# Second layer normalisation of a decoder layer moved onto TensorE: tiles transposed unnormalised, mean and offset added in the PSUM bank

## The diff under test

Each finished tile of the second sum is scaled by g in place during the down projection (ScalarE). The rows of g and b are loaded, split into high and low parts and kept on four groups of 32 partitions. The raw tiles are transposed into a PSUM bank without closing it; one more product of 128 partitions and 512 columns adds to that bank minus the mean times g, and the deviation times b, both split into two parts. The deviation is transposed too, its reciprocal is taken per token, and ScalarE and VectorE multiply by it while they copy a bank out. The eight sample columns are packed so that one bank holds all their rows. The stores are nine blocks of 512 columns.

```diff
--- before.py
+++ after.py
@@ -201,6 +201,7 @@
             ("skip_weights_lo", 2 * KT * P), ("ffn_scratch", 2144))
         NW = N + 2
         gy_hi, gy_lo = overlay(("skip_x_and_hidden", KT * N + 6 * N), ("scaled_sums_hi", KT * NW), ("scaled_sums_lo", KT * NW))
+        norm_rows, norm_stats = overlay(("skip_to_h_lo", 31064), ("norm_rows", D), ("skip6", 13 * N - D), ("norm_stats", 2 * N))
         work = sb("work", 42000)
 
         def cutter(tensor, start, end):
@@ -311,6 +312,13 @@
         h_tmp = [work[:, 14320 + N * j:14320 + N * (j + 1)] for j in range(4)]
         w_cols = [small[:, 64 + 2 * j:66 + 2 * j] for j in range(2)]
         zero = small[:, 68:69]
+        row_marks, row_sign, rstd_cols = small[:, 70:72], small[:, 72:73], small[:, 76:79]
+        raw_rows = [late_par[:, 512 * g:512 * g + 512] for g in range(3)] + [work[:, 41216:41728]]
+        gb_rows = [norm_rows[:, 512 * g:512 * g + 512].bitcast(F32R) for g in range(4)]
+        y_packed = work[:, 34232:34360]
+        std_packed = work[:, 34360:34360 + 4 * B]
+        new_stats, stats = norm_stats[:, 0:P], norm_stats[:, N:2 * N]
+        Y_CHUNKS = [(0, 0, 2), (0, 1, 3), (0, 2, 4), (1, 0, 1), (0, 3, 0), (1, 1, 7), (2, None, 6), (1, 2, 2), (1, 3, 3)]
 
         def sems(*names):
             return [sem(n) for n in names]
...
@@ -604,19 +616,26 @@
                 if o == 1:
                     store_up(FT // UP_PAIRS - 1, UP_PAIRS)
             store_up(FT // UP_PAIRS, 1)
-            with sp.Fori(1, KT // 4) as i:
+            with sp.Fori(1, KT // 4 - 1) as i:
                 for o in range(12):
                     load_down(i, o)
-            big3 = big[:, 0:2 * D].rearrange("p (c d) -> p c d", c=2)
-            for g in range(4):
-                cols = slice(512 * g, 512 * g + 512)
-                sp.wait_ge(yt_act, g + 1)
-                sp.wait_ge(yt_dve, 2 * g + 1)
-                sp.dma_start(out["y_prompt"].rearrange("(c p) d -> p c d", p=P)[:, :, cols], big3[:, :, cols]
-                             ).then_inc(y_stored, 16)
-                sp.wait_ge(yt_dve, 2 * g + 2)
-                sp.dma_start(out["y_sample"][:, cols], big[0:B, 2 * D + 512 * g:2 * D + 512 * g + 512]).then_inc(y_stored, 16)
-            sp.wait_ge(y_stored, 8 * 16)
+            sp.wait_ge(rows_zero, 2)
+            for first, name in ((0, "ln2_g"), (32, "ln2_g"), (64, "ln2_b"), (96, "ln2_b")):
+                for dst, c0 in ((late_par[first:first + 2, 0:1536], 0), (work[first:first + 2, 41216:41728], 1536)):
+                    cols = dst.shape[1]
+                    sp.dma_start(dst, a[name][:, c0:c0 + cols].to_broadcast([2, cols])).then_inc(rows_in2, 16)
+            for o in range(12):
+                load_down(KT // 4 - 1, o)
+            for n, (c, g, _) in enumerate(Y_CHUNKS):
+                sp.wait_ge(*((yt_dve if n % 2 else yt_act), n // 2 + 1))
+                rows = big[:, 512 * n:512 * n + 512]
+                if c < 2:
+                    sp.dma_start(out["y_prompt"][c * P:(c + 1) * P, 512 * g:512 * g + 512], rows).then_inc(y_stored, 16)
+                else:
+                    for g in range(4):
+                        sp.dma_start(out["y_sample"][:, 512 * g:512 * g + 512], rows[B * g:B * g + B]
+                                     ).then_inc(y_stored, 16)
+            sp.wait_ge(y_stored, 12 * 16)
 
             sp.wait_ge(k_stored, H * 16)
             sp.wait_ge(v_stored, H * 16)
@@ -698,10 +717,21 @@
                 cols = slice(k * N, (k + 1) * N)
                 pool.tensor_tensor(h_lo[:, cols].bitcast(F32R), h_tmp[k % 4], h_hi[:, cols], ALU.subtract).then_inc(h_ready, 1)
 
-            pool.wait_ge(mean_copied, 2)
-            for g in (0, 1):
-                pool.tensor_tensor(groups[g], groups[g], mean_y[1].unsqueeze(1).to_broadcast([P, 4, N]), ALU.subtract
-                                   ).then_inc(cent_ready, 1)
+            pool.wait_ge(zv_read, LN_BASE[1] + 9)
+            pool.memset(late_par[:, 0:1536], 0.0).then_inc(rows_zero, 1)
+            pool.memset(work[:, 41216:41728], 0.0).then_inc(rows_zero, 1)
+            pool.wait_ge(zv_read, LN_BASE[1] + KT)
+            pool.memset(norm_stats[:, 0:5 * 4 * B], 0.0).then_inc(stats_zero, 1)
+            pool.wait_ge(yg_ready, KT)
+            pool.tensor_copy(y_packed.rearrange("p (k g b) -> p k g b", k=4, g=4),
+                             x3[:, :, T:N].rearrange("p (g k) b -> p k g b", k=4)).then_inc(packed, 1)
+            pool.wait_ge(std_ready, 2)
+            pool.tensor_copy(std_packed.rearrange("p (g b) -> p g b", g=4), std_sb[1][:, T:N].unsqueeze(1).to_broadcast([P, 4, B])
+                             ).then_inc(packed, 1)
+            pool.wait_ge(stats_ready, 2)
+            pool.wait_ge(stats_zero, 1)
+            pool.tensor_copy(norm_stats[:, 0:5 * 4 * B].rearrange("p (g c) -> p g c", g=4)[:, :, 0:B].bitcast(F32R),
+                             stats[:, T:N].unsqueeze(1).to_broadcast([P, 4, B])).then_inc(new_ready, 1)
 
 
         @block.tensor
@@ -1204,15 +1234,49 @@
                 if n == 1:
                     mean_of_first(1, down_base)
             statistics(1)
-            for g in range(4):
-                for c in range(3):
-                    if g > 1:
-                        pe.wait_ge(*((yt_act, g - 1), (yt_dve, 2 * g - 3), (yt_dve, 2 * g - 2))[c])
-                    for k in range(4):
-                        pe.wait_ge(h_ready, KT + 4 * g + k + 1)
-                        tile = xtile(4 * g + k)[:, c * P:min(N, (c + 1) * P)]
-                        last = transpose(bank[2 * c + g % 2][0:tile.shape[1], k * P:(k + 1) * P], tile)
-                    last.then_inc(yt_done, 1)
+
+            def turned(dst, src, first):
+                return pe.matmul(dst, src, ident[:, :], is_transpose=True, start=first, stop=False)
+
+            def rows_of(n):
+                c, g, b = Y_CHUNKS[n]
+                if n > 6:
+                    pe.wait_ge(yt_dve if n % 2 == 0 else yt_act, 1)
+                for k in range(4):
+                    if c < 2:
+                        pe.wait_ge(yg_ready, 4 * g + k + 1)
+                        turned(bank[b][:, k * P:(k + 1) * P], xtile(4 * g + k)[:, c * P:(c + 1) * P], k == 0)
+                    else:
+                        pe.wait_ge(packed, 1)
+                        turned(bank[b][0:4 * B, k * P:(k + 1) * P], y_packed[:, 4 * B * k:4 * B * (k + 1)], k == 0)
+
+            def normal_part(n):
+                c, g, b = Y_CHUNKS[n]
+                if c < 2:
+                    last = pe.matmul(bank[b][:, :], stats[:, c * P:(c + 1) * P].bitcast(F32R), gb_rows[g], start=False, stop=True)
+                else:
+                    pe.wait_ge(new_ready, 1)
+                    for g in range(4):
+                        last = pe.matmul(bank[b][0:4 * B, :], new_stats[:, 4 * B * g:4 * B * g + 4 * B].bitcast(F32R), gb_rows[g],
+                                         start=False, stop=g == 3)
+                last.then_inc(yt_done, 1)
+
+            pe.wait_ge(zv_read, LN_BASE[1] + KT)
+            for n in range(5):
+                rows_of(n)
+            pe.wait_ge(std_ready, 2)
+            pe.wait_ge(var_ready, 2)
+            for c in range(2):
+                transpose(bank[5][:, c * P:(c + 1) * P], std_sb[1][:, c * P:(c + 1) * P])
+            pe.wait_ge(packed, 2)
+            transpose(bank[5][0:4 * B, 2 * P:3 * P], std_packed).then_inc(rstd_tr, 1)
+            pe.wait_ge(rows_ready, 4)
+            pe.wait_ge(stats_ready, 2)
+            for n in range(5):
+                normal_part(n)
+            for n in range(5, len(Y_CHUNKS)):
+                rows_of(n)
+                normal_part(n)
 
 
         @block.scalar
@@ -1528,7 +1592,11 @@
                 act.wait_ge(mean_done, ln + 1)
                 act.wait_ge(sq_used, (KT - 2) * (ln + 1))
                 act.activation(mean_sq[ln], bank[7][:, 0:N], ACT.Square).then_inc(msq_ready, 1)
-                copy(mean_y[ln], bank[7][:, 0:N], 1.0 if ln else -1.0).then_inc(mean_copied, 1)
+                if ln:
+                    scaled_y(KT - 1)
+                    copy(stats[0:64].bitcast(F32R), bank[7][0:64, 0:N], -1.0).then_inc(stats_hi, 1)
+                else:
+                    copy(mean_y[ln], bank[7][:, 0:N], -1.0).then_inc(mean_copied, 1)
                 act.wait_ge(var_ready, ln + 1)
                 act.activation(std_sb[ln], std_sb[ln], ACT.Sqrt, bias=small[:, 6:7]).then_inc(std_ready, 1)
 
@@ -1617,26 +1685,43 @@
                 k0, k1 = DOWN_PARTS[o % 3]
                 high(3 * i + first, SPLIT_DOWN % 4 + o, k_tiles=k1 - k0)
 
+            def scaled_y(n):
+                act.activation(xtile(n), xtile(n), ACT.Identity, scale=ln_par[:, 32 + n:33 + n], bias=zero
+                               ).then_inc(yg_ready, 1)
+
+            def split_rows():
+                act.wait_ge(rows_in2, 8 * 16)
+                for g in range(4):
+                    copy(gb_rows[g], raw_rows[g])
```

(99 more changed lines are left out.)

## The program it belongs to

```python
def layer_norm(x, g, b):
    xf = x.astype(jnp.float32)
    mu = jnp.mean(xf, axis=-1, keepdims=True)
    var = jnp.mean(jnp.square(xf - mu), axis=-1, keepdims=True)
    return ((xf - mu) * lax.rsqrt(var + LN_EPS) * g.astype(jnp.float32) + b.astype(jnp.float32)).astype(x.dtype)

def decoder_layer(...):
    ...
    h = layer_norm(alpha * x + merged @ w_out, ln1_g, ln1_b)
    ffn, conv_new = conv_ffn(h, conv0, w_up, conv_w, conv_b, w_down)
    y = layer_norm(alpha * h + ffn, ln2_g, ln2_b)
    return y, k, v, s_re, s_im, conv_new
```

## Where the time went without the edit

| | before |
|---|---|
| median of 3 runs | 1665.5 us (1662.22 to 1666.22) |
| profiled execution | 1665.56 us |
| its span in the trace | 1663.8 us |
| TensorE matmul busy | 1634.7 us (98%) |
| VectorE busy | 1141.2 us (69%) |
| ScalarE busy | 665.2 us (40%) |
| GpSimd busy | 429.3 us (26%) |
| granted TensorE clock, mean | 0.993 |

### One profiled run, no edit

One profiled execution on the slowest core, in us unless ns is written; L12 is line 12 of the kernel. 1 busy time (PEld: TensorE's weight loads), 2 busy tenths in 40 slices (PEclk: granted clock), 3 DMA queues, 4 the chain that ended last, 5 costly groups with the idle time before them and its releaser, 6 DMA issues. The chain is left out here.

```text
span 1663.8 us, 31326 instructions
## 1 busy us (share of the span) xinstructions
PE 1634.7 (98%) x11730; PEld 1459.1 (88%) x11730; DVE 1141.2 (69%) x1769; ACT 665.2 (40%) x1021; POOL 429.3 (26%) x363
## 2 busy tenths in 40 slices
PE   8999999999999999999998999999999999999997
PEld 7878777777777776899998999999999999999995
DVE  2373887987988943776778977777777675555555
ACT  2121344344343323433545844444444444333333
POOL 1066577777777620000006300000000000000001
PEclk9999999999999999999999999999999999999998
DMA  9669799999999988667664665766667666666651
GB/s 249 198 213 349 248 398 387 384 397 392 389 392 392 379 281 255 183 178 191 175 188 115 192 177 156 204 176 191 169 171 195 185 177 171 176 178 184 181 152 53
DMA packets 472151, 391.81 MB, mean 235 GB/s; under 512 B 23550, under 2 KB 436123, under 8 KB 472028
## 3 DMA queue, kind: packets, MB, share of 16 engines
q1 hardware_dynamic: 401388, 323.27, 62.9%
q10 hardware_dynamic: 70656, 67.11, 12.5%
HBM read 385.24 MB, written 5.46 MB: 235 GB/s over the span
## 5 line engine op out<-in xcount | busy, mean ns | idle before, releaser
L762 PE MATMUL bank<-work,weight_ring 128*128 128x264 f32 x2176 | 515.7, 391 | 2.2 <-DMA weight_ring<-in_w_in 2.2
L1510 ACT ACTIVATE weights_hi<-weight_ring 128x2048 fp32r<-128x2048 f32 (+1 forms) x166 | 309.7, 1865 | 470.3 <-PE bank L1115 328.6
L762 PEld LDWEIGHTS bank<-work,weight_ring 128*128 128x128 f32 x2176 | 404.1, 190 | 88.4 <-issue 23.4
L2007 DVE TENSOR_TENSOR weights_lo<-weight_ring,weights_hi 128x2048 fp32r<-128x2048 f32 (+1 forms) x166 | 371.0, 2236 | 111.2 <-ACT weights_hi L1510 69.7
L661 POOL TENSOR_TENSOR work<-work 128x512 f32<-128x512 f32 x256 | 319.4, 1277 | 94.3 <-DMA work<-in_cache_k 73.7
L1114 PE MATMUL bank<-h_hi,weights_hi 128*128 128x264 f32 x1184 | 291.6, 284 | 0.0
L1115 PE MATMUL bank<-h_lo,weights_hi 128*128 128x264 f32 x1184 | 290.9, 284 | 0.0
L1114 PEld LDWEIGHTS bank<-h_hi,weights_hi 128*128 128x128 f32 x1184 | 223.1, 188 | 0.0
L1115 PEld LDWEIGHTS bank<-h_lo,weights_hi 128*128 128x128 f32 x1184 | 222.6, 188 | 0.0
L1840 DVE TENSOR_REDUCE work<-work 128x8 f32<-128x512 f32 x256 | 163.1, 676 | 32.1 <-POOL work L661 32.1
L703 POOL TENSOR_TENSOR work<-work,ffn_scratch 128x1056 f32<-128x1056 f32 x2 | 4.8, 2408 | 691.0 <-ACT ffn_scratch L1223 691.0
(11 more groups left out here) (295 smaller groups left out, 2211.7 us busy)
## 6 DMA issues: line engine op xcount, KB each, us to landing
weight_ring<-in_w_up SPq DMA_DIRECT2D x86, 1024.0 KB, 5.6
work<-in_cache_k SPq DMA_DIRECT2D x128, 512.0 KB, 7.6
work<-in_cache_v SPq DMA_DIRECT2D x128, 512.0 KB, 7.2
weight_ring<-in_w_in ACTq DMA_DIRECT2D x60, 1024.0 KB, 14.6
weight_ring<-in_w_down SPq DMA_DIRECT2D x32, 1024.0 KB, 5.9
weight_ring<-in_w_out SPq DMA_DIRECT2D x16, 1024.0 KB, 5.8
weight_ring<-in_w_down SPq DMA_DIRECT2D x16, 704.0 KB, 4.9
weight_ring<-in_w_proj_attn SPq DMA_DIRECT2D x16, 512.0 KB, 4.1
```

Of the source, the lines that this page charges most:

```text
L762: last = pe.matmul(bank[(n + m) % 2][:, 0:N], chunk_weight(g, k - c * per, m), tiles[k], start=(k == 0), stop=(k == len(tiles) - 1))
L1510: act.activation(w_hi[:, (j % 2) * KT * P:(j % 2) * KT * P + k_tiles * P].bitcast(F32R), slot3(j, 0, k_tiles).rearrange("p k m -> p (k m)" ...
L2007: dve.tensor_tensor(w_lo[:, cols].bitcast(F32R), slot3(off % SLOTS, 0, k_tiles).rearrange("p k m -> p (k m)"), w_hi[:, cols], ALU.subtract ...
```

## Timing with the edit

Run time went down by 0.72%.

After the change the kernel takes 1653.0 us (median of 5 runs, 1651.89 to 1654.77) against 1664.43 us (5 runs, 1661.99 to 1666.22): 11.4 us less, a ratio of 0.9928 with a 95% interval of 0.9913 to 0.9943.

The account below looks back on a forecast made before the run. TensorE bounds the down projection, then the exposed tail: transposes to 1642.4, first products about 1643, TensorE to 1648.0, eviction and stores to 1652.6; about 11 us saved, 1654.5. Predicted 1655 us, range 1651 to 1661.

Parts of the forecast that it names:

- The down projection, the product by w_down, ends when it did: Late down projection: TensorE busy all 20.00 us, VectorE 9.75, ScalarE 7.44, so added work there should not delay its end.
- The feared loss: Down projection: new wait and ScalarE's eight row passes cost TensorE two or three parts of about 5 us; about 1669; slower 0.03.
- Twenty raw transposes start at once behind the statistics, at full clock, 0.12 us each: Start of the tail: raw transposes follow immediately, keep full clock at about 0.12 us each, and end at 1642.4.
- First products about 3.1 us behind the statistics: Tail, after raw transposes: three transposes and a tiny reciprocal bring the first products to about 1643.
- TensorE done 8.1 us behind the statistics: Tail: twelve 512-column products at 0.26 us and sixteen more transposes take 5.0 us, to 1648.0.
- Last eviction 0.57 us, then 4.0 us of stores: End of tail: eviction 0.57, SyncE queue about 0.6, then 3.4 us from last prompt store's issue; span ends 1652.6.
- The 0.6: End of tail: store issues queued on SyncE behind the four sample stores, about 0.6 us.
- The rival: Tail: clock falls to half at once, TensorE's part takes some 7 us more, about 1661.5, just above range; no separate chance.
- The sum, 1654.5: Whole kernel: span ending at 1652.6 instead of 1663.8, about 11 us saved, gives 1654.5 us.

## Review

### Why the prediction was right

The time lay inside the predicted range, and the steps by which it was reached held; each is given below with what was measured.

The main cause: the change took the passes over the sixteen tiles, all but the copy out of PSUM, from the serial stretch behind the statistics: the centring and division with its full reciprocal (GpSimd and VectorE) and the scaling on ScalarE. That stretch (the tail), from the last statistics product to the end of the span, fell from 23.9 to 12.2 us, and the measured time by 11.4 us (1664.43 to 1653.0). Neither kind of pass had carried the gain by itself. With the scaling pass left out of the old kernel the stretch was still 22.0 us: from the reciprocal on VectorE's passes then ran without a break until 17.2 us behind the statistics, and the stores ended 4.8 us later. With the scaling put back behind the statistics in the new kernel (no centring or division there) it was 20.7 us, since sixteen passes took 8.08 us on ScalarE with TensorE waiting for each tile. Only with both gone did TensorE, at 7.04 us of uninterrupted work (1638.29 to 1645.33), become the chain. The old kernel without centring and division, its scaling kept, was not run; the run with the scaling put back stands in for it.

- *The down projection, the product by w_down, ends when it did.* Right: it took 251.4 us in both traces, TensorE busy for 20.00 of 20.00 us in a late stretch of it, VectorE there 11.34 us after 9.75. The feared loss, weight loads delayed by the new wait and by ScalarE's eight passes that split the rows of g and b, did not come. Those eight took longer than feared (0.61 and 0.80 us each instead of 0.57) and ran in one block from 1575.47 to 1580.47, but the next weight split followed at 1580.37, and ScalarE then idled for 1.87 us before the one after it.
- *Twenty raw transposes start at once behind the statistics, at full clock, 0.12 us each.* Right: the granted clock was 1.00 to the end of TensorE's work, and a transpose took 0.109 us. That the price was so near is partly luck: I had halved 0.22, the mean of 24 old transposes, of which the first waited for ScalarE (one in 0.50 us), nine ran at half clock (0.244 each) and the last ones at full clock. The Trainium skill, in "TensorE: Matmul & The Clock Gate", section "Part 4: PE-mode transpose", says that transposes don't count as busy for the clock in the way that other products do. The traces here bear that out only in part. In the old kernel, with nothing but transposes on TensorE, the granted clock was 0.50 from 1646.5 to 1650.5 and 0.89 from 1650.5 to 1653, so it rose; yet from 1656 to 1660, with TensorE busy for 3.90 of 4.00 us of transposes, it stayed at 0.50.
- *First products about 3.1 us behind the statistics.* It was 2.5, because TensorE reached them without any pause: the split statistics were written at 1640.36, TensorE came to them at 1640.80. Held back until the statistics were ready, the same transposes made the stretch 2.5 us longer, with 2.32 us of idleness before them.
- *TensorE done 8.1 us behind the statistics.* It was 7.04. A product of 512 columns took 0.23 us, not 0.26: I had divided a group's 1.50 us by its 11 products, which counts the drain of the last one; the chain of waits gives 1.34 us for those 11.
- *Last eviction 0.57 us, then 4.0 us of stores, 0.6 of them for the queue on SyncE.* These were 0.78 (a ScalarE pass with a scale and a bias per partition, where the plain copy took 0.57) and 4.36. Of the latter, 1.76 us pass until SyncE has issued the last store (1646.14 to 1647.90), behind four sample stores that occupied it from 1645.09 to 1647.02, and 2.6 us until the span ends. The 0.6 had come from no row.
- *The rival: if the clock falls to half at once, TensorE's part takes some 7 us more.* It did not fall. Nor is the clock by itself where the gain came from: with extra products keeping the old kernel's TensorE at 1.00 through the tail, the stretch was 23.2 us and the time 0.9991 of the old (0.9981 to 1.0002), since TensorE then waited about 1 us in each later group for ScalarE and ScalarE 1.06 for VectorE. In the new kernel, where TensorE is the chain, full clock does count: with 0.244 us at half clock against 0.109 per transpose, its 7.04 us would about double. That is an estimate; no run held the whole new tail at half clock.

The sum, 1654.5, was 1.5 us above the measured 1653.0: the tail came to 12.2 us where the terms add up to 12.7 (the engines 0.8 better, the stores 0.4 worse), and the kernel before, timed again beside the new one, lay 1.1 us lower. So the mechanism held, and the close number owes something to errors of either sign.

What the change did not collect also has a number: the engines finish 21.2 - 7.9 = 13.3 us sooner in the tail, and 1.7 us of that are given back because the stores end 4.4 us behind the last eviction instead of 2.7. In the window from 1643 to 1646 the transfers ran at 380 GB/s with the DMA engines' share at 1.03, and the 2.16 MB of stores (264 x 2048 x 4 bytes) would take 5.7 us at that rate, of the 8.6 us from the first issue at 1641.93 to the end; that is an estimate, not a test. Between 1647 and 1648 the share was down to about a third: the DMA engines had little to do while SyncE was still issuing. Whether fewer issues or another order would win this back was not tried.

### What to carry to other kernels

Behind a reduction that everything waits for, count the passes over all tiles on every engine. Those that don't need the reduction's result (here the scaling and the transposition) can go before it or beside it. Those that do (mean, offset, reciprocal) can often be put into a product that adds to the bank, or into the eviction's multiplication by a scalar. Removing one pass of a pipeline that has another of about equal length buys little (here 4.0 of 13.3 us to the last eviction, and 1.9 of 11.7 to the end); look for the form that removes both. When the engines' tail has become short, look next at how the last stores are issued and how many fall together.

### What the runs showed of the hardware

- A transpose of 128x128 float32 went at 0.109 us each at a granted clock of 1.00 (20 in 2.18 us). At 0.50, in the kernel before, it was 0.244 (9 in 2.20 us, four of them with only 8 columns of data). The price more than doubles, but full clock in the old tail was worth only 0.7 us of 23.9.
- TensorE kept its full clock over a pause of 2.32 us when transposes without gaps followed. With the scaling put back behind the statistics, the same pause followed by one transpose every 0.5 us was followed by a clock of 0.50 from 1644 to 1648; it was back at 1.00 from 1650, behind the last transposes and the products.
- A ScalarE pass over 128x512 took 0.57 us as a plain copy out of the bank, but 0.78 with a scale and a bias per partition.
- VectorE's multiplication of 128x1056 values by the reciprocal took 3.26 us while GpSimd worked on another group beside it, and 1.23 to 1.25 us otherwise.
- Four sample stores of 16 KB each occupied SyncE's queue for 1.93 us, 0.48 each; a prompt store of 256 KB took about as long to issue (0.36 to 0.65 us, 0.44 in the median).
